# Weighing strided value units three units ahead instead of two

## What was changed

After the products of unit `u`, TensorE weighs strided units up to `u + 3`; it was up to `u + 2`. Local units were weighed up to `u + 3` already. No instruction, buffer, bank or wait is added or removed; only the place of the strided weighings in TensorE's queue moves, and the first of them now stands behind the products of unit 13.

```diff
                 if u == 3:
                     turn_probs(PAIRS - 1)
                 values(u)
-                ahead = 4 if weighed < LOCAL else 3
-                while weighed < min(UNITS, u + ahead):
+
+                while weighed < min(UNITS, u + 4):
                     weigh(weighed)
                     weighed += 1
```

## What the kernel has to compute

```python
for g, (window, dilation) in enumerate(((128, 1), (512, 4), (2048, 16))):
    o, lse = dilated_window_group(q[:, :, g], k[:, :, g], v[:, :, g], window, dilation)
    ...
w = jax.nn.softmax(jnp.stack(lses, axis=0), axis=0)
o = jnp.sum(w[..., None] * jnp.stack(outs, axis=0), axis=0)
o = o.reshape(B_, S_, ATTN_OUT_WIDTH) @ w_out
```

## Baseline

| | |
|---|---|
| time, median of three | 346.9 us |
| the profiled execution's own time | 346.96 us |
| its span, slowest core | 345.1 us (cores 343.3 to 345.1) |
| TensorE matmuls busy over the span | 323.1 us (94%) |
| VectorE, ScalarE busy | 183.1 us (53%), 100.9 us (29%) |
| 200 to 226 us: TensorE, VectorE, ScalarE busy; DMA share | 25.29, 20.37, 18.42 of 26 us; 1.00 |
| 226 to 249 us: the same | 22.25, 16.68, 14.26 of 23 us; 0.78 |
| granted TensorE clock in both stretches | 1.00 |

### Its profile

The page is one execution under the profiler, slowest core; times in us unless marked ns, Lnnn a source line. Parts: engine busy times, 40 slices in busy tenths (PEclk is TensorE's granted clock), DMA queues, the critical chain, the costliest instruction groups (busy, mean ns, idle before and its releaser), DMA issues.

```text
span 345.1 us, 7648 instructions; the slowest of 8 cores (343.3 to 345.1 us)
## 1 busy us (share of the span) xinstructions
PE 323.1 (94%) x3326; PEld 262.6 (76%) x3326; DVE 183.1 (53%) x370; ACT 100.9 (29%) x196; POOL 33.3 (10%) x44
## 2 busy tenths in 40 slices
PE   0899998999999999999999999999899999999991
PEld 0699997878888888888877898999766766666660
DVE  0034466728395475919887567889336231122134
ACT  1001344121123213121536467777301311111110
POOL 1011110213122121213020000000001000000001
PEclk9999999999999999999999999999999999999998
DMA  6999999992715245160649999999388999999951
GB/s 121 358 303 323 320 330 299 307 324 112 245 42 204 80 165 175 72 239 7 245 133 292 311 341 338 338 331 353 126 280 300 291 315 338 342 338 339 342 200 30
DMA packets 13096, 85.87 MB, mean 249 GB/s; under 512 B 1604, under 2 KB 2116, under 8 KB 3464
## 3 DMA queue, kind: packets, MB, share of 16 engines
q1 hardware_dynamic: 12904, 85.26, 74.2%
q10 hardware_dynamic: 160, 0.13, 0.1%
HBM read 85.12 MB, written 0.26 MB: 247 GB/s over the span
## 4 chain that ended last, share of the span: by engine, by line
PE 68%; issue 23%; DVE 3%; DMA 3%; ACT 1%; POOL 0%; SPq 0%; POOLq 0%; DVEq 0%; ACTq 0%
PE bank L435 9%; PE bank L437 8%; PE bank L436 8%; PE bank L484 7%; PE bank L463 7%; PE bank L594 4%; PE bank L468 4%; PE bank L601 4%; PE bank L603 3%; PE bank L602 3%; DMA raw_a<-in_w_qk 3%; PE bank L670 2%; PE bank L578 2%; PE bank L579 2%; PE bank L529 1%
## 5 line engine op out<-in xcount | busy, mean ns | idle before, releaser
L435 PE MATMUL bank<-xth,wh 128*128 128x512 f32 x128 | 51.6, 403 | 1.3 <-issue 1.3
L437 PE MATMUL bank<-xth,wl 128*128 128x512 f32 x128 | 49.9, 390 | 0.0
L436 PE MATMUL bank<-xtl,wh 128*128 128x512 f32 x128 | 49.9, 390 | 0.0
L601 PE MATMUL bank<-wh,yh 128*68 128x128 f32 x192 | 40.4, 243 | 2.3 <-DVE yl L1062 2.2
L1194 POOL TENSOR_TENSOR krot<-krot 128x512 f32<-128x512 f32 (+1 forms) x23 | 24.1, 1049 | 142.6 <-DVE krot L983 142.6
L603 PE MATMUL bank<-wh,yl 128*68 128x128 f32 x192 | 37.0, 225 | 0.0
L602 PE MATMUL bank<-wl,yh 128*68 128x128 f32 x192 | 37.0, 225 | 0.0
L463 PE MATMUL bank<-raw_a,xw 128*64 128x128 f32 x384 | 25.6, 288 | 10.1 <-DMA raw_a<-in_w_qk 10.1
L463 PEld LDWEIGHTS bank<-raw_a,xw 128*64 128x64 f32 x384 | 22.2, 144 | 13.9 <-issue 13.9
L1138 DVE TENSOR_SCALAR cv<-bank,convp 128x64 f32<-128x64 f32 x22 | 6.6, 340 | 48.3 <-PE bank L741 48.3
L1062 DVE TENSOR_TENSOR yl<-bank,yh 128x272 fp32r<-128x272 f32 (+1 forms) x32 | 25.3, 800 | 12.4 <-ACT yh L870 12.3
(11 more groups left out here) (127 smaller groups left out, 518.4 us busy)
## 6 DMA issues: line engine op xcount, KB each, us to landing
raw_a<-in_w_qk SPq DMA_DIRECT2D x23, 1024.0 KB, 8.7
raw_b<-in_w_up SPq DMA_DIRECT2D x13, 1024.0 KB, 21.8
raw_b<-in_w_v SPq DMA_DIRECT2D x8, 1024.0 KB, 13.5
raw_b<-in_w_down SPq DMA_DIRECT2D x5, 1024.0 KB, 24.7
raw_c<-in_w_up SPq DMA_DIRECT2D x5, 1024.0 KB, 31.3
raw_a<-in_w_v SPq DMA_DIRECT2D x4, 1024.0 KB, 7.4
raw_a<-in_w_up SPq DMA_DIRECT2D x4, 1024.0 KB, 17.6
raw_a<-in_w_out SPq DMA_DIRECT2D x3, 1024.0 KB, 26.0
```

What stands on the lines that cost most here:

```text
L435: mm(o, sh, mh, start=i == 0, stop=False)
L436: mm(o, sh, ml, start=False, stop=False)
L437: last = mm(o, sl, mh, start=False, stop=i == n - 1)
L601: mm(o, a, h, start=first, stop=False, skip_group_check=True)
```

## On the chip

Faster: a run takes 1.0% less time than it did.

The changed kernel took 343.26 and 343.54 us, against 346.9 us before: a ratio of 0.9899, 95% interval 0.9866 to 0.9931. That is 3.5 us faster (346.9 times 0.0101). Three further executions, in which two cores showed a lower granted clock (0.91) and which took 364.3 us, are left out of that ratio.

A forecast was written before the change was run, and what follows sets the result against it. TensorE was taken to set the pace from 205 to 249 us, with stalls from one unit's latency; removing them gave 346.9 - 3.2 = 343.7 us, range 342.7 to 345.2.

The forecast's parts named there:

- Stalls of TensorE's weight loads, 3.2 us in nine waits, all go: TensorE, 205 to 249 us: value-product weight loads' waits for `yl` vanish in steady state, at the transition and last unit.
- 0.27 us lost on every other unit: TensorE's strided weighings: one takes 0.89 us unhindered but 1.16 us where the products behind it wait.
- The banks cause no new wait: Unit next but two reuses the place of the unit whose products were just issued, which had waited for its remainder.
- VectorE just keeps up with 2.46 us per unit: VectorE, strided units: 1.19 us of remainder and 1.21 us of weight split make 2.40 us, overlapping a little.
- The gain reaches the end: Feed-forward weights, released by the last value products, start earlier at DMA share 0.78; the whole 3.2 us reaches the end.
- VectorE or the feed-forward transfers set the end: Strongest rival, end of kernel: time stays at 346.7 us; a result within 0.5% was given 0.11.

## Afterwards

### Why the prediction was right

The forecast was 343.7 us with a range of 342.7 to 345.2, and the changed kernel took 343.26 and 343.54 us (ratio 0.9899, interval 0.9866 to 0.9931).

**The cause.** The gain comes from hiding one unit's latency. A strided unit's rounding on ScalarE and remainder on VectorE end 2.7 us after TensorE is done issuing its weighing (210.81 to 213.49), and the old order put only 2.46 us of TensorE work in between, one unit's products and one weighing. The stall that follows lies itself between the next unit's weighing and its products, so the next unit has its 2.7 us (213.27 to 216.00) and does not stall; that is why it was every other unit that did. The new order puts twice the work there, 4.95 us (210.94 to 215.89), and no value product waits for a unit. From the last local weighing (its second part, L579) to the last `z` transposes (L650), a stage called so below, the trace took 46.50 us before and 43.13 us after, 3.37 us less, and all eight cores show it within 0.1 us. This was tried from both sides. With the old order, and VectorE's unit remainders from the second strided unit on cut to half of the heads, the stage fell to 44.65 us and the kernel to 344.32 from 346.38 us; with the new order the same cut gave nothing, 43.14 us. With the old order and half of the weight split's remainder left out, as much off VectorE per unit but off no unit's latency, the kernel stayed at 346.32 us (ratio 0.9996).

**What was predicted, step by step.**

- *Stalls of TensorE's weight loads, 3.2 us in nine waits, all go.* Right: no such wait is left. By distances it was 3.37 us. Up to the third strided weighing it was 0.80 us: 7.02 us before (202.90 to 209.92) against 6.22 us of the same work after (202.94 to 210.05, less 0.89 us for the one more weighing in it). From there to the last weighing it was 1.36 us in six stalls: 33.46 us before (209.92 to 243.38) against 32.10 after (207.59 to 239.69). Behind the last weighing it was 1.21 us in the seventh stall and the last unit's: 6.02 us before (243.38 to 249.40) against 4.81 after (239.69 to 246.07, less 1.57 us for the one more unit's products in it).
- *0.27 us lost on every other unit.* Right in kind and a little high in size: the distances between weighings, alternately about 2.47 and 2.70 us, became 2.46 to 2.48 throughout, 0.23 us per stall.
- *The banks cause no new wait.* Right. But the order did bring a new wait, for another buffer, that was not foreseen. ScalarE's rounding of the next value weights (L798) overwrites a buffer that the products of the unit in hand still read. With weighing one unit further ahead, ScalarE reaches that instruction before those products end, and waits 1.9 us in five waits, up to 0.4 us each; VectorE then waits 1.5 us for it. It held up no product: the weights are split three units ahead, and the remainder of the unit weighed at 210.05 ends 2.06 us before its products in spite of it.
- *VectorE just keeps up with 2.46 us per unit.* Right: TensorE holds 2.47 us with it. Nor did it hold anything up, since 0.5 us less of it per unit made the changed kernel no faster in the stage (43.14 against 43.13 us).
- *The gain reaches the end.* Right: the last value product releases the feed-forward weight loads, which start at 245.70 instead of 249.03 us, 3.33 us earlier, and the part behind takes 95.3 us where it took 95.7. Those 0.4 us are not put down to the change: on the seven other cores of the execution before, that part took 95.2 to 95.4 us, and with the old order and the lighter weight split, which gained nothing, it took 95.3. Counted as waits, 3.2 us was forecast, the distance gave 3.37 and the timed runs 3.5; the 0.1 us between the last two is within the interval.

**What stood on the other side.** The fear was that VectorE or the feed-forward transfers set the end. VectorE's load was ruled out by the lighter weight split, and the transfers began earlier by the whole gain. That the gain comes only from the transition between local and strided units was tried too: with only the first two strided units weighed earlier, the stage gained 0.59 us, the kernel 1.1 (345.26 us), and the repeated stalls stayed. Half a microsecond of that 1.1 lies outside the stage, and its cause stays open.

### What to carry to other kernels

When a producer's result passes through two other engines before it comes back, compare the time of that chain with the work that the queue order puts between issue and use; the engine's busy share hides the deficit (matmul rows read 96.7% busy, with 7% of the time to be won). Here a small deficit, 2.7 against 2.46 us, showed as a stall on every other unit. Moving the producer one place forward removed it with no further buffer, as three pairs of banks were there and the old order used two units of lead. Lightening an engine helps only where the work lies on that chain: the same half microsecond per unit was worth 1.85 us of the stage on it and nothing beside it.

### What the runs showed of the hardware that was not expected

Halving the columns of the unit remainder on VectorE, from 544 to 272 per partition, took it from about 1.17 us to between 0.63 and 0.72 us, so it is not quite proportional; halving the weight split, from 1024 to 512 columns, took it from 1.22 to between 0.67 and 0.72 us.

Rounding and remainder of a strided unit, 1.17 us each, are most of the 2.7 us chain, and they are dear for their size. On VectorE its 544 columns took nearly as long as the 1024 columns of the weight split (1.22 us). The 272 columns of a local unit, also read from PSUM, took 0.44 us there, where 272 columns of a strided unit took 0.63 to 0.72. On ScalarE the 544 columns took longer than 1024 columns of weights (1.07 us), and the 272 of a local unit took 0.40 us. A strided unit is written with a step of four elements and a local one in sequence; whether that step is the reason was not tried.

Nothing else was unexpected: the granted clock stayed at 1.00 in the stage though TensorE's weight loads went from 92.7% to 99.9% busy.
